# The layer norms' inverse standard deviation: a power of minus one half on GpSimd instead of a square root on ScalarE and a reciprocal on VectorE

## The diff under test

The variance plus epsilon is raised to the power -0.5 by two GpSimd instructions, issued behind the second of the four pair sums of the next tile (for the last tile, behind its fourth). VectorE no longer takes a reciprocal, ScalarE no longer takes a square root; VectorE waits for GpSimd ahead of its first product.

```diff
     def ln_pool_(tag, tiles):
+        def inverse(i):
+            n = tiles[i][1]
+            ln_dve.wait_ge(pool, (tag, "var", i))
+            pool.tensor_scalar(var[:, 0:n], var[:, 0:n], EPS, None, ALU.add).then_inc(
+                ln_pool.h, ln_pool.tick((tag, "ve", i)))
+            const_ready.wait_ge(pool, "half")
+            ln_pool.on(pool, pool.tensor_tensor(rstd[:, 0:n], var[:, 0:n], half_t.to_broadcast([128, n]), ALU.pow),
+                       (tag, "ve", i)).then_inc(ln_pool.h, ln_pool.tick((tag, "rstd", i)))
+
         for i, (c0, n) in enumerate(tiles):
...
+                if i > 0 and p == 1:
+                    inverse(i - 1)
+        inverse(len(tiles) - 1)
...
         def variance(i):
             ln_mm.wait_ge(dve, (tag, "s", i, 3))
-            if i > 0:
-                ln_act.wait_ge(dve, (tag, "std", i - 1))
...
-        def inverse(i):
-            n = tiles[i][1]
-            ln_act.wait_ge(dve, (tag, "std", i))
-            step(dve.reciprocal(rstd[:, 0:n], var[:, 0:n]), 0)
-
         def mul(i, dc):
             x = xtl[i % 2][:, dc, 0:n]
+            if dc == 0:
+                ln_pool.wait_ge(dve, (tag, "rstd", i))
             step(dve.tensor_tensor(x, x, rstd[:, 0:n], ALU.mult), 0 if dc == 0 else None, "n", i, dc)
...
-            if part == 4:
-                inverse(i)
...
-        def std(i):
-            n = tiles[i][1]
-            ln_dve.wait_ge(act, (tag, "var", i))
-            step(act.activation(var[:, 0:n], var[:, 0:n], AF.Sqrt, bias=eps_t), "std", i)
...
-                if i > 0 and dc == 3:
-                    std(i - 1)
...
-        std(len(tiles) - 1)
```

## What the kernel has to compute

```python
def layer_norm(x, g, b):
    mu = jnp.mean(xf, axis=-1, keepdims=True)
    var = jnp.mean(jnp.square(xf - mu), axis=-1, keepdims=True)
    return (xf - mu) * lax.rsqrt(var + LN_EPS) * g + b
...
def trunk_layer(x, ...):
    mix, ... = token_mix(x, ...)
    x1 = layer_norm(ALPHA * x + mix, p['ln1_g'], p['ln1_b'])
    ff, conv_buf = conv_ffn(x1, ...)
    x2 = layer_norm(ALPHA * x1 + ff, p['ln2_g'], p['ln2_b'])
```

## Where the time went without the edit

| | |
|---|---|
| time, median of 3 runs | 3054.22 us (3049.76 to 3127.16) |
| profiled execution: time | 3050.0 us |
| its span, slowest core | 3048.9 us (the cores: 3031.6 to 3048.9) |
| TensorE busy (matmul) | 2143.5 us, 70% of the span |
| VectorE busy | 1665.8 us, 55% |
| ScalarE busy | 1131.0 us, 37% |
| GpSimd busy | 477.8 us, 16% |
| chain that ended last | TensorE 42%, VectorE 18%, DMA 10%, issue 10%, ScalarE 9%, SyncE's queue 9%, GpSimd 2% |

### One profiled run, no edit

One profiled execution on the slowest core, in us unless ns is written; L12 is line 12 of the kernel. 1 busy time (PEld: TensorE's weight loads), 2 busy tenths in 40 slices (PEclk: granted clock), 3 DMA queues, 4 the chain that ended last, 5 costly groups with the idle time before them and its releaser, 6 DMA issues.

```text
span 3048.9 us, 35108 instructions; the slowest of 8 cores (3031.6 to 3048.9 us)
## 1 busy us (share of the span) xinstructions
PE 2143.5 (70%) x12136; PEld 1083.5 (36%) x12136; DVE 1665.8 (55%) x2469; ACT 1131.0 (37%) x1552; POOL 477.8 (16%) x564
## 2 busy tenths in 40 slices
PE   4456539995558877886854665399955686978876
PEld 1234314442223334443422443144422332544433
DVE  7067425442657735775453773354436677357735
ACT  1221133321456625564243111432214565155523
POOL 1446300001100000000106562000011000100001
PEclk8777569998779988998976776699977799989988
DMA  9712541137334313331175118221273433043202
GB/s 166 86 26 31 60 120 30 32 56 151 111 114 69 63 35 104 56 56 35 35 168 73 26 25 126 53 44 31 43 152 124 120 63 55 35 116 52 49 28 80
DMA packets 253614, 220.92 MB, mean 72 GB/s; under 512 B 130304, under 2 KB 206848, under 8 KB 249088
## 3 DMA queue, kind: packets, MB, share of 16 engines
q0 software_dynamic: 28432, 91.76, 18.4%
q1 hardware_dynamic: 225008, 126.91, 17.3%
HBM read 247.86 MB, written 61.33 MB: 101 GB/s over the span
## 4 chain that ended last, share of the span: by engine, by line
PE 42%; DVE 18%; DMA 10%; issue 10%; ACT 9%; SPq 9%; POOL 2%; another core or an unknown queue 0%; DVEq 0%; ACTq 0%; POOLq 0%
PE psa L1652 12%; PE psa L1174 11%; PE psa L1681 9%; PE psa L1183 4%; DVE arena L1777 4%; DVE arena L731 4%; DMA arena<-xT 3%; ACT arena L1541 3%; SPq L611 3%; DMA arena<-res 3%; ACT arena L1711 3%; DVE arena L745 2%; DVE arena L1787 2%; ACT arena L1721 2%; DVE arena L1485 2%
## 5 line engine op out<-in xcount | busy, mean ns | idle before, releaser
L1652 PE MATMUL psa<-arena 128*128 128x512 bf16 (+1 forms) x3520 | 673.6, 352 | 135.1 <-ACT arena L1711 132.6
L1777 DVE SCALAR_TENSOR_TENSOR arena<-arena 128x1184 f32<-128x1184 f32 (+1 forms) x352 | 465.7, 1365 | 210.4 <-ACT arena L1721 210.4
L1652 PEld LDWEIGHTS psa<-arena 128*128 128x128 bf16 x3520 | 316.2, 99 | 490.9 <-issue 175.2
L1174 PE MATMUL psa<-arena 128*128 128x512 bf16 (+1 forms) x1920 | 398.3, 351 | 90.7 <-DVE arena L1220 54.3
L1681 PE MATMUL psa<-arena 128*128 128x512 bf16 (+2 forms) x2112 | 347.8, 327 | 79.0 <-DVE arena L1787 79.0
L1721 ACT ACTIVATE arena<-arena 128x1184 f32<-128x1184 f32 (+1 forms) x176 | 229.8, 1308 | 297.9 <-DVE arena L1766 163.0
L1466 DVE SCALAR_TENSOR_TENSOR arena<-arena,psa 128x512 f32<-128x512 f32 (+2 forms) x176 | 95.7, 556 | 416.7 <-PE psa L1681 210.7
L1529 ACT ACTIVATE arena<-arena 128x512 bf16<-128x512 f32 (+2 forms) x176 | 91.8, 532 | 563.4 <-DVE arena L1466 558.4
L1195 ACT ACTIVATE arena<-psa,arena 128x512 f32<-128x512 f32 (+1 forms) x240 | 149.3, 624 | 339.3 <-PE psa L1174 328.7
L1174 PEld LDWEIGHTS psa<-arena 128*128 128x128 bf16 x1920 | 174.8, 99 | 278.3 <-issue 101.3
L1681 PEld LDWEIGHTS psa<-arena 128*128 128x128 bf16 x2112 | 186.3, 101 | 236.1 <-issue 91.1
(11 more groups left out here) (144 smaller groups left out, 2454.7 us busy)
## 6 DMA issues: line engine op xcount, KB each, us to landing
arena<-w_up POOLq DMA_DIRECT2D x88, 512.0 KB, 5.1
res<-arena SPq DMA_DIRECT2D x44, 512.0 KB, 3.0
arena<-res SPq DMA_DIRECT2D x40, 512.0 KB, 5.9
arena<-w_m POOLq DMA_DIRECT2D x16, 1088.0 KB, 9.3
arena<-ufd SPq DMA_DIRECT2D x8, 1088.0 KB, 13.4
ufd<-arena SPq DMA_DIRECT2D x16, 512.0 KB, 6.3
ys<-arena SPq DMA_DIRECT2D x32, 256.0 KB, 2.2
arena<-ys SPq DMA_DIRECT2D x128, 64.0 KB, 2.2
```

Source lines behind the costliest of these rows:

```text
L1174: i_ = pe.matmul(pgt, w[:, 3 * k + i, :], xb[:, k, c0:c0 + n], start=k == 0, stop=k == KC - 1)
L1652: i_ = pe.matmul(out, wup[ui % 3][:, k, j, :], xb[:, k, c0:c0 + n], start=k == 0, stop=k == KC - 1)
L1777: step(dve.scalar_tensor_tensor(o, h[:, j, t:W + t], s_[:, c_:c_ + 1], o, ALU.mult, ALU.add), 1 if t == 2 else None)
```

## Forecast, written ahead of the run

The prediction took the norms' loop of VectorE and buffer reloads as the bound, with the power on it: 17 x 45 = 765 us, less about 110 us, is +650 us, so 3700 us, range 3080 to 5800 us.

## Measured

The kernel now needs 42.1% more time.

The changed kernel takes 4336.4 us (median of 4 runs, 4332.12 to 4338.34) against 3051.99 us for the kernel before in the same comparison: a ratio of 1.4207, 95% interval 1.4177 to 1.4236, or 1284 us more. The slowest core's span is 4335.9 us.

The account below looks back on a forecast made before the run.

Parts of the forecast that it names:

- The inverse deviation lies on a loop of sums, norm, store and reload: In the layer norms, VectorE and the reloading of two buffers form one loop; delaying a tile's first product delays the next load.
- a break-even of 5.2 us: Output projection, 512-column tile: power starts at about 802.9 us, products started at 808.06 us, so 5.2 us of power costs nothing.
- The price of the power: GpSimd's power on 512 columns: between 190 us with nothing overlapped and about 5 us; a quarter of 190 us, 45 us, likeliest.
- The sum of 17 tiles' worth of 512 columns: All norms, nearly all exposed: 17 x 45 = 765 us, less about 110 us removed or slack, is +650 us.
- The way to the other side: In the norms, 370 ns are start-up, power streams at 1.4 us: 2980 us; faster by over 2% was given 0.07.

## Afterwards

### Why the prediction was right about the direction and short on the size

The cause of the 1284 us is the arithmetic of the power on GpSimd: 0.159 us for each column of 128 partitions, 81.95 us for a tile of 512 columns. With that instruction alone replaced by a multiplication of the same shape, operands and place, which took 1.04 us, the kernel ran at 0.9875 of the time before, where the full change runs at 1.4207. With the power over one sixteenth of the columns, 5.45 us a tile, it ran at 0.9993. And the loss lies in the norms alone: their six stretches went from 783 to 2077 us, the rest of the span from 2255 to 2252 us.

- *The inverse deviation lies on a loop of sums, norm, store and reload, so that a delay of the first product is paid in full.* Right. In the output projection the period of a tile went from 34.27 to 111.2 us, that is by 76.9 us, or the power's 81.95 us less 5.0 us; a break-even of 5.2 us was forecast. Over the kernel VectorE waited 1350.8 us for 1394.9 us of powers, 97% of them. What the step left out is a second way to the same loss, through GpSimd's order and TensorE (below).
- *The price of the power, taken as 45 us a tile.* This is the step that failed, by its size. It was a quarter of 190 us, the excess of the one-column power over an ordinary pass (593 - 220 ns) paid at each of 512 columns with nothing overlapped. The measured price is 0.159 us a column, 43% of that excess of 0.37 us. One column shows the fixed part and the arithmetic together, and no row of the kernel before split them; a second width would have. The quarter was a choice between 190 us and a lower end of about 5 us that no row bore out, so only the direction followed from the rows: any price well over the break-even loses.
- *The sum of 17 tiles' worth of 512 columns, less about 110 us for what is removed or was slack.* Right as a form: 3054 + 1394.9 - 110 is 4339 us with the measured powers, against 4336.4 us. By the timelines the 110 us were 101 us, 1394.9 us less the 1294 us by which the norms' stretches grew. The forecast of 3700 us goes wrong by the price alone.
- *The way to the other side: if the power streamed like a pair sum, 2980 us.* Its condition didn't hold, and its time was too good as well. The multiplication in its place saved some 38 us, not some 75 us. The products did start 3.5 us sooner in a tile, but VectorE then waited 1.51 us for TensorE's next chunk, which ends about 15.3 us into a tile's period in either kernel. This period of the output projection fell by 1.04 us, from 34.27 to 33.23 us, and over all cores the medians of such periods fell by 1.9 to 2.4 us in the output projections and 0.2 to 1.3 us in the down projections: in the period looked at the reciprocal had in good part run beside TensorE, not ahead of it. Most of the gain, some 26 us, came in the short last parts of the norms.

VectorE's wait is not the only path on which the power is paid. With square root and reciprocal put back and the power still computed, but read by nobody, the kernel took 4100.86 us against 3036.04 us: GpSimd's pair sums stand behind the power, TensorE's sums behind them, and in TensorE's order the next tile's matmuls too. So some 1065 us, against 1284 us for the full change, are there without any engine using the result.

The Trainium skill, in "GPSIMD Engine Reference", section 3.1, gives about 2.6 cycles an element at 1.2 GHz for a two-input pass on GpSimd, which as an estimate is 1.1 us for 512 columns. The multiplication here took 1.04 us and agrees; the power took 79 times the multiplication's time. The Trainium skill, in "ScalarE: Activation LUTs", section What it computes, sends an inverse square root to VectorE's reciprocal and ScalarE's square root. The kernel before does both, in the other order, and is the faster one here (3051.99 against 4336.4 us); its reciprocal took 3.35 us on 512 columns.

TensorE's granted clock fell from a mean of 0.855 on the slowest core before to 0.754 after. While a power runs TensorE has next to nothing to do: in 80 us inside one power it was busy 7.67 us, and the granted clock there was 0.54, near the lower of its two levels (1.2 GHz). This is the table of that stretch in the changed kernel (us; busy time of TensorE, its weight loads, VectorE, ScalarE and GpSimd; granted clock, DMA share, GB/s):

```profile
770.00:850.00 80.00, 7.67 (x22) 2.85 (x22) 0.96 (x2) 0.63 (x1) 80.00 (x1) 0.54 0.00 0
```

The lower clock explains little of the loss: TensorE's busy time rose only from 2143.5 to 2164.8 us. That the clock fell because TensorE stood still fits these rows but was not tested by itself.

### What to carry to other kernels

An operation that looks cheap on one column says little about 512: put it on the trace at two widths before moving it, and split start from price per column. An engine that is 16% busy is free only as long as what stands behind the new work in its order isn't needed; here the pair sums were, and the work cost over 1000 us even unused. And what a removal is worth goes by who is waiting next: 3.35 us of reciprocal a tile of 512 columns gave back 0.2 to 2.4 us inside the loops, where TensorE was just behind it in the period that was looked at.

### What the runs showed of the hardware

The power on GpSimd is linear in the columns from 8 to 512: 1.66 us at 8, 4.18 at 24, 5.45 at 32, 20.75 at 128, 61.55 at 384 and 81.95 us at 512. The one-column power in the gating branch took 0.59 us on average, somewhat above the 0.50 us that the line gives for one column. The multiplication with the same operands took 0.40 us at 128 columns and 1.04 us at 512, so the difference is the arithmetic's and not the operands'.
